# Encoder trunk on 8 cores: four modulation units are computed ahead of the scan, in the weights' raw slots, and the output projection's weights are fetched in the scan

**Trace summary.** One profiled execution on the slowest core, in us unless ns is written; L12 is line 12 of the kernel. 1 busy time (PEld: TensorE's weight loads), 2 busy tenths in 40 slices (PEclk: granted clock), 3 DMA queues, 4 the chain that ended last, 5 costly groups with the idle time before them and its releaser, 6 DMA issues.

```text
span 898.2 us, 23058 instructions; the slowest of 8 cores (892.3 to 898.2 us)
## 1 busy us (share of the span) xinstructions
PE 775.4 (86%) x10022; PEld 603.9 (67%) x10022; DVE 520.3 (58%) x970; ACT 451.2 (50%) x826; POOL 124.9 (14%) x179
## 2 busy tenths in 40 slices
PE   3999987687888788888898999999999768988896
PEld 1699976455566465555577999999887635745553
DVE  0397846344355454543346777776436645689984
ACT  1455432444354444531436655554337545687864
POOL 0000002441423414320000000000002332000000
PEclk9999999889799989978899999999999989999997
DMA  9998441744435536443151655565654543599960
GB/s 272 321 326 250 141 141 41 221 157 142 155 107 200 193 109 204 135 135 118 53 190 47 191 187 187 180 179 172 219 189 167 162 140 116 141 270 306 308 195 12
DMA packets 37828, 156.71 MB, mean 174 GB/s; under 512 B 4448, under 2 KB 6304, under 8 KB 31200
## 3 DMA queue, kind: packets, MB, share of 16 engines
q1 hardware_dynamic: 37728, 155.24, 54.1%
HBM read 154.80 MB, written 0.26 MB: 173 GB/s over the span
## 4 chain that ended last, share of the span: by engine, by line
PE 39%; ACT 9%; DVE 8%; issue 2%; POOLq 0%; POOL 0%; ACTq 0%; DVEq 0%
PE ps L1114 6%; PE ps L1219 5%; PE ps L1155 5%; PE ps L1157 5%; PE ps L1156 5%; ACT split_w L1306 3%; PE ps L1288 3%; PE ps L967 2%; DVE split_w L1709 2%; PE ps L609 1%; ACT squares L1539 1%; ACT conv L1676 1%; PE ps L1250 1%; DVE h_lo L2066 1%; PE ps L797 0%
## 5 line engine op out<-in xcount | busy, mean ns | idle before, releaser
L1709 DVE TENSOR_TENSOR split_w<-raw_w,split_w 128x1024 fp32r<-128x1024 f32 x143 | 175.2, 1238 | 57.4 <-ACT split_w L1306 57.0
L1306 ACT ACTIVATE split_w<-raw_w 128x1024 fp32r<-128x1024 f32 x149 | 155.5, 1052 | 51.0 <-PE ps L1114 30.8
L1155 PE MATMUL ps<-h_hi,split_w 128*128 128x256 f32 x352 | 99.9, 284 | 1.4 <-DVE h_lo L2066 1.3
L1156 PE MATMUL ps<-h_lo,split_w 128*128 128x256 f32 x352 | 99.6, 283 | 0.0
L1157 PE MATMUL ps<-h_hi,split_w 128*128 128x256 f32 x352 | 99.6, 283 | 0.0
L1155 PEld LDWEIGHTS ps<-h_hi,split_w 128*128 128x128 f32 x352 | 67.6, 192 | 1.9 <-DVE h_lo L2066 1.0
L1157 PEld LDWEIGHTS ps<-h_hi,split_w 128*128 128x128 f32 x352 | 67.6, 192 | 0.0
L1156 PEld LDWEIGHTS ps<-h_lo,split_w 128*128 128x128 f32 x352 | 67.6, 192 | 0.0
L1288 PE MATMUL ps<-split_w,ho_hi 128*66 128x512 f32 x176 | 55.8, 398 | 8.8 <-DVE split_w L1709 8.4
L1318 ACT ACTIVATE unit_row<-ps 128x256 f32<-128x256 f32 x48 | 18.3, 382 | 79.8 <-PE ps L609 73.7
L666 PE MATMUL ps<-x_split,split_w 128*128 128x256 f32 x192 | 55.2, 287 | 2.1 <-DVE x_split L1749 2.0
(11 more groups left out here) (308 smaller groups left out, 1636.7 us busy)
## 6 DMA issues: line engine op xcount, KB each, us to landing
late_unit<-in_ada_w SPq DMA_DIRECT2D x40, 1024.0 KB, 5.8
raw_w<-in_up SPq DMA_DIRECT2D x68, 512.0 KB, 4.0
raw_w<-in_down SPq DMA_DIRECT2D x36, 512.0 KB, 4.3
raw_w<-in_proj_w SPq DMA_DIRECT2D x24, 512.0 KB, 11.9
first_unit<-in_ada_w SPq DMA_DIRECT2D x8, 1024.0 KB, 19.7
more_w<-in_up SPq DMA_DIRECT2D x9, 512.0 KB, 6.9
raw_w<-in_rw_o SPq DMA_DIRECT2D x8, 512.0 KB, 3.6
raw_w<-in_at_q SPq DMA_DIRECT2D x6, 512.0 KB, 3.7
```

Of the source, the lines that this page charges most:

```text
L1155: mm(bank(up_bank(t, x)), wh[:, o:o + P], h_hi[:, k], start=(k == 0), stop=False)
L1156: mm(bank(up_bank(t, x)), wh[:, o:o + P], h_lo[:, k], start=False, stop=False)
L1306: A(split_w[:, piece_part[n], 0], raw_slots[raw_slot[n]], ACT.Copy).then_inc(w_hi, 1)
L1709: V.tensor_tensor(split_w[:, piece_part[n], 1], raw_slots[raw_slot[n]], split_w[:, piece_part[n], 0].bitcast(F32), ALU.subtract).then_inc( ...
```

**Timings so far.**

| what | value |
|---|---|
| time, median of 3 runs | 904.25 us (903.32 to 906.32) |
| the profiled execution's own time | 900.03 us |
| its span, slowest core | 898.2 us |
| mean granted TensorE clock, die 0 / die 1 | 0.945 / 0.948 |
| TensorE, VectorE, ScalarE, GpSimd busy | 775.4, 520.3, 451.2, 124.9 us |
| 127.3 to 151.6 us (preparation): TensorE busy, granted clock, GB/s | 16.40 us, 0.93, 98 |
| 151.6 to 180.0 us (stage -1) | 20.51 us, 0.81, 197 |
| 180.0 to 430.0 us (stages 0 to 6) | 207.17 us, 0.90, 149 |
| the 40 late units' matmuls in the scan | 151.7 to 424.9 us |
| fetch of a late unit, issue to landing | 5.8 us median |
| gather, one transfer, issue to landing | 1.8 / 4.1 / 5.6 us (shortest, median, longest) |

**Task.**

```python
def _trunk(x, c, P):
    sc = jax.nn.silu(c)
    for l in range(DEPTH):                       # DEPTH = 2, D = 1024
        mod = sc @ P['ada_w'][l] + P['ada_b'][l] # 1024 x 6144: 24 of the kernel's 48 units for each layer
        sh_m, sc_m, g_m, sh_f, sc_f, g_f = (m[:, None, :] for m in jnp.split(mod, 6, axis=-1))
        h = _rmsnorm(x, ng[0]) * (1 + sc_m) + sh_m
        # layer 0: RWKV-7 mixer (projections, scan over the tokens in two directions, o @ w_o)
        # layer 1: grouped-query attention
        x = x + g_m * _rmsnorm(out, ng[1])
        h = _rmsnorm(x, ng[2]) * (1 + sc_f) + sh_f
        f = _conv_ffn(h, P['ffn_up'][l], P['ffn_conv_w'][l], P['ffn_conv_b'][l], P['ffn_down'][l])
        x = x + g_f * _rmsnorm(f, ng[3])
```

**Change tried.** Units 8 to 11 get buffers of their own in eight of the nine raw slots and are fetched as the last projection pieces leave these. TensorE multiplies them in the preparation of pair 0, among idle products that are cut from 38 to 20, and ScalarE copies them between the first and the second group of exponentials. The 36 units left are spread over the stages as 5, 5, 5, 5, 4, 4, 4, 4; a stage with four has none at level 2. With that, the batches of eight end at other places in the stages, and their columns are multiplied in stages 0, 2, 3 and 5 in place of 1, 3, 4 and 6. The nine pieces that used to lie in the raw slots (the output projection's eight and one more) are fetched in the first two stages of the scan, one behind each unit's fetch.

```diff
--- before.py
+++ after.py
@@ -230,6 +230,9 @@
 
         first_units = [at(u * KT * UNIT, f"first_unit{u}", [P, KT, UNIT]) for u in range(4)]
         first_units += [at(WORK_AT + u * KT * UNIT, f"first_unit{4 + u}", [P, KT, UNIT]) for u in range(4)]
+        EARLY = 4
+        early_slot = (6, 0, 2, 4)
+        early_units = [at(RAW_AT + early_slot[x] * D, f"early_unit{x}", [P, KT, UNIT]) for x in range(EARLY)]
         late_units = [at((2 + s) * KT * UNIT, f"late_unit{s}", [P, KT, UNIT]) for s in range(2)]
 
 
@@ -380,6 +383,7 @@
             "rows_in", "lora_in", "pair_in", "gate_in", "parts_in", "stored"))
         piece_in = [sem(f"piece_in{r}") for r in range(NRAW + NMORE)]
         late_in = [sem(f"late_in{s}") for s in range(2)]
+        early_in = [sem(f"early_in{x}") for x in range(EARLY)]
 
         w_hi, w_lo_pool, w_lo_dve, w_used = (sem(n) for n in ("w_hi", "w_lo_pool", "w_lo_dve", "w_used"))
         c_ready, unit_done, row_out, cols_mm, gains_in = (sem(n) for n in (
@@ -488,12 +492,14 @@
             if u < BATCH:
 
                 return first_units[u], piece_in[u], 16
-            return late_units[u % 2], late_in[u % 2], 16 * ((u - BATCH) // 2 + 1)
+            if u < BATCH + EARLY:
+                return early_units[u - BATCH], early_in[u - BATCH], 16
+            return late_units[u % 2], late_in[u % 2], 16 * ((u - BATCH - EARLY) // 2 + 1)
 
 
         batch_uses = ((0,), (1,), (2, 3), (4,), (5,), (6, 7))
 
-        batch_stage = {1: 1, 3: 2, 4: 3, 6: 4}
+        batch_stage = {0: 1, 2: 2, 3: 3, 5: 4}
         batch_gains = [sum(len(u) for u in batch_uses[:b + 1]) for b in range(len(batch_uses))]
 
         def wait_sum(eng, T):
@@ -507,7 +513,13 @@
         HIGH = dict(scan=0, mlp0=KT, keys=KT + 2, queries=KT + 4, out=KT + 5, mlp1=KT + 7)
         LOW = dict(scan=0, mlp0=KT, keys=KT + 4, queries=KT + 8, out=KT + 9, mlp1=KT + 11)
 
-        stage_units = lambda i: range(BATCH + 5 * (i + 1), BATCH + 5 * (i + 2)) if i < KT - 1 else range(0)
+        stage_counts = (5, 5, 5, 5, 4, 4, 4, 4, 0)
+        stage_units = lambda i: range(BATCH + EARLY + sum(stage_counts[:i + 1]), BATCH + EARLY + sum(stage_counts[:i + 2]))
+
+        def unit_at(i, l):
+
+            levels = range(LEVELS) if stage_counts[i + 1] == LEVELS else (0, 1, 3, 4)[:stage_counts[i + 1]]
+            return stage_units(i)[list(levels).index(l)] if l in levels else None
 
         @block.sync
         def _(sp):
@@ -529,7 +541,7 @@
                 sp.dma_start(raw_slots[raw_slot[n]], sources[n]).then_inc(piece_in[raw_slot[n]], 16)
 
             def load_unit(u):
-                if u >= BATCH + 2:
+                if u >= BATCH + EARLY + 2:
 
                     sp.wait_ge(unit_done, u - 1)
                 where, arrived, _ = unit_place(u)
@@ -563,12 +575,17 @@
             sp.dma_start(pair_cols[:], pair_w[0]).then_inc(pair_in, 16)
             sp.dma_start(gbt[:], gate_w[0]).then_inc(gate_in, 16)
             sp.dma_start(own_ct[:], own_consts).then_inc(own_in, 16)
-            for n in range(NRAW, P_RWO + NRAW):
+            for n in range(NRAW, P_RWO):
                 load(n)
+            for x in range(EARLY):
+                for n in range(P_RWO - NRAW, P_RWO):
+                    if raw_slot[n] in (early_slot[x], early_slot[x] + 1):
+                        wait_lows(sp, n)
+                load_unit(BATCH + x)
 
             sp.wait_ge(w_used, 3 * KT)
-            load_unit(BATCH)
-            load_unit(BATCH + 1)
+            load_unit(BATCH + EARLY)
+            load_unit(BATCH + EARLY + 1)
 
             def load_pair(r):
 
@@ -576,10 +593,14 @@
                 sp.dma_start(pair_cols[:], pair_w[r]).then_inc(pair_in, 16)
 
             load_pair(1)
+            left = iter(range(P_RWO, P_RWO + NRAW))
             for i in range(-1, KT):
                 for x, u in enumerate(stage_units(i)):
                     if u + 2 < UNITS:
                         load_unit(u + 2)
+                    if u < BATCH + EARLY + NRAW:
+                        sp.wait_ge(unit_done, BATCH + EARLY)
+                        load(next(left))
                     if x == 2 and i + 3 < KT:
                         load_pair(i + 3)
                     if u % BATCH == BATCH - 1:
@@ -916,9 +937,8 @@
 
             def late_unit(i, l):
 
-                units = stage_units(i)
-                if l < len(units):
-                    u, r = units[l], i + 2
+                u, r = unit_at(i, l), i + 2
+                if u is not None:
                     if l == 0:
                         pe.wait_ge(bon_in, 2 * r)
                     elif r < KT:
@@ -932,8 +952,8 @@
 
             def unit_taken(i, l):
 
-                if l < len(stage_units(i)):
-                    pe.wait_ge(row_out, stage_units(i)[l] + 1)
+                if unit_at(i, l) is not None:
+                    pe.wait_ge(row_out, unit_at(i, l) + 1)
 
             def columns_taken(i):
 
@@ -944,7 +964,8 @@
                 if i in batch_stage:
                     if i + 2 < KT:
                         pe.wait_ge(evac, 4 * (i + 2) + 4)
-                    pe.wait_ge(var_root, i)
+                    if i:
+                        pe.wait_ge(var_root, i)
                     mod_columns(batch_stage[i], ps[:, 6, 0:BLOCKS])
 
             def gate_rows(z, b):
@@ -1079,7 +1100,13 @@
             key_scales(0)
             lora_decays(0, (2, 3))
             lora_rates(0, (7, 1))
-            idle_products(38, 5)
+            unit(BATCH, 0, 0)
+            unit(BATCH + 1, 4, 0)
+            idle_products(6, 5)
+            for x in range(2, EARLY):
+                pe.wait_ge(row_out, BATCH + x - 1)
+                unit(BATCH + x, (0, 4)[x % 2], 0)
+            idle_products(14, 5)
             for i in range(-1, KT):
                 stage(i)
             meanwhile(KT - 1, 2)
@@ -1435,9 +1462,8 @@
                 last.then_inc(tr_in, 1)
 
             def late_out(i, l):
-                units = stage_units(i)
-                if l < len(units):
-                    unit_out(units[l], 7, UNIT)
+                if unit_at(i, l) is not None:
+                    unit_out(unit_at(i, l), 7, UNIT)
 
             def output_high(b):
                 act.wait_ge(gated, b + 1)
@@ -1512,6 +1538,8 @@
             decays(0, (2, 3), 0)
             rates(0, (7, 1), 2)
             exponentials(0, 0)
+            for x in range(EARLY):
+                unit_out(BATCH + x, (0, 4)[x % 2], 0)
             exponentials(0, 1)
             for i in range(-1, KT):
                 stage(i)
```

**After the run.** New time over old: 1.0145, so slower.

The changed kernel is slower: medians of four executions 918.88 us against 905.29 us of the kernel before, ratio 1.0145 with an interval of 1.008 to 1.021. The forecast was 902.5 us.

What follows compares the result with a forecast made beforehand. The scan's chain of waits was taken to run mostly through TensorE, elsewhere between ScalarE and VectorE. Terms -4.0 - 1.0 + 3.8 + 0.5 = -0.7 us, about -1.7 with another microsecond: 902.5 us, range 898.5 to 907.0.

Steps and rivals of the forecast that it cites:

- The load's allowance, 0.5 us: Stages -1 and 0: nine fetched pieces add half a megabyte to each unit's megabyte; 0.5 us allowed.
- Its argument for the other side: Extra fetches stall stage -1 by 7 us or more, stage 1 costs 2 us: 908 us; slower by over 0.3%, chance 0.20.
- The gather's wait, 3.8 us: Level 4 of stage -1: unit 16 waits for the gather, so the copy of kb slips; 3.8 us added.
- the wait that TensorE felt: Stage 0 loses its gather wait, of which TensorE felt 0.97 us; counted as -1.0 us.
- the next wait: Unit 40's gather wait in stage 5 goes and an equal one comes at unit 24, stage 1; 0 net.
- What it counted as free: Preparation: four added units' matmul groups and copies fit in ScalarE's 4.34 us of idle time; counted 0.
- The gain, 4.0 us: Stages 3 to 6: the level-2 unit of each leaves the chain, 4 x 1.00 = 4.0 us saved.
- The further microsecond: Stages 3 to 6: the mended spacing of the fetches may give another microsecond.

**Why the prediction was wrong.**

**The main cause.** The change fetches nine weight pieces, 4.5 MB, in the first two stages of the scan, where the kernel before fetches them during the projections. That is what costs the time. With the fetches cut to 16 of 1024 columns and all else kept, the changed kernel took 902.96 us, 0.9986 times the kernel before, where with them it takes 1.0145 times: 0.0159 of some 905 us is 14.4 us (by the two intervals, 8 to 21). With nothing but the late fetch added to the kernel before, that kernel took 914.77 us, 1.0125 times (1.0038 to 1.0212).

Inside the trace ScalarE's copy of kb, which ends each stage, serves as a mark. The marks of the end of stages 0 and 6 (us), TensorE's gaps in stages -1 and 0, the time from the entry of one block of TensorE's instructions to the begin of the next one's packet there, and the landing of one transfer of the gather (median, 151 to 230 us), each over the eight cores in one trace:

| | mark 0 | mark 6 | gaps, us | next packet after, us | gather lands after, us |
|---|---|---|---|---|---|
| before the change | 210.7 | 426.0 | 3.1, 1.8 | 2.1 | 4.5 |
| before, with the late fetch alone | 218.0 | 431.6 | 4.4, 3.1 | 3.0 | 6.1 |
| after the change | 226.2 | 438.4 | 8.8, 6.7 | 4.1 | 6.1 |
| after, without the bytes | 216.7 | 428.7 | 6.6, 3.7 | 3.1 | 3.8 |
| the same, and unit 16 in stage 0 in place of stage -1 | 212.4 | 423.8 | 4.5, 4.3 | 3.0 | 3.7 |

(Unit 16 is the first of its batch, and ScalarE copies it only when the gather of the batch ahead has landed.) So by the marks of stage 0, which scatter least (about 1 us), the bytes cost 9.5 us in the changed kernel and 7.3 in the kernel before, and by those of stage 6 (some 2 us) 9.7 and 5.6. (The time goes by the slowest of eight cores and other executions, so its 14.4 us for the bytes are not the same figure as the mean's 9.7.)

**How the bytes act.** They make small and urgent transfers land late. The first path is TensorE's instructions. TensorE stands still inside groups of matmuls, which wait for no semaphore, for the times given as gaps above. After the change each of the 93 gaps of 1.3 us or more from 151 to 430 us ends about 2.4 us after an instruction packet (queue q8) has begun, against a chance of 0.17 for a packet in any one microsecond, and every gap, of whatever length, stands at the border of a block of 256 instructions. The trace fits the Trainium skill, "Runtime: NRT & Kernel Launch", section "Instruction fetch mechanics", in that instructions come in blocks of 16 KiB, 256 instructions, through a transfer queue (here 1.29 MB in 79 packets, 16 KB each). That page's remark that the cost of crossing a block is mostly hidden fits by number and not by time: on each core some 50 borders are crossed from 151 to 430 us, and 19 of them show a gap before the change and 21 after, but these take 24.6 us up to the end of stage 6 before and 34.4 us after. The Trainium skill's "DMA: Bandwidth & Descriptors", section "Queues, rings and completion order", says that each transfer engine takes its queues by turns, a packet at a time, the refill queue among them, which would delay a refill behind weight packets. The q1 packets, which carry the weights, fill 96.5% of the engines around one such refill, and the refills do begin later with the bytes than without (4.1 and 3.1 us after the entry of the block ahead); that they stood in line in between is argued.

The second path is the gather: each of its transfers lands 6.1 us after its issue with the bytes and 3.8 without, and ScalarE's wait for it in stage -1 was 9.5 us and 7.4 without the bytes (10.28 and 6.92 on core 0). The third is the clock: the granted clock of stage 0 is 0.74 on average in place of 0.85 (0.76 and 0.90 on core 0), 0.79 without the bytes, and a unit behind a gap of 2.27 us ran at 1.2 GHz (1.94 us in place of 1.07). The gaps and the waits together are what was measured; how much each would cost alone wasn't separated.

**Half of the gaps are not the bytes' doing.** Of the 10.6 us that the gaps of stages -1 and 0 grow by, 5.4 are there without the bytes. The four early units put 92 more of TensorE's weight loads and matmuls ahead of stage -1 (128 of the units, less 36 of idle products), and that moves the borders of all blocks behind them to other places in the stages. The border that lies in the solver ahead of the third unit of stage -1 in the kernel before (161.02 us on core 0, a gap of 0.23 us; 0.1 us on average) lies inside the second unit after the change, and the gap there is 2.0 us on average without the bytes and 3.2 with them. The prediction didn't price this. What it costs in time was not separated, but with the bytes gone and unit 16 moved the end of stage 0 still came 1.7 us later than before the change.

**The load's allowance, 0.5 us: the step that failed.** The prediction saw half a megabyte added to each unit's megabyte in stages -1 and 0 and allowed 0.5 us for it, with no working. Measured, the term is 9.7 us at the end of stage 6, and 5.6 us where nothing but the late fetch was added to the kernel before. The prediction priced neither the instruction fetch, which shows in the trace of the kernel before as idle time put down to "issue" inside groups, nor the gather behind the bytes, which it took at its old 6.5 to 8 us and which took 10.3. Its argument for the other side did name this load and the later gather, at 908 us, and was still 11 us short.

**Moving the pieces doesn't help.** Fetched in stages 3 to 5, they left stage 0 ending at 215.4 us in place of 226.2 but made those three stages 7.2 us longer (913.86 us, 1.010 times). With unit 16 moved as well the kernel stands level with the one before: 1.0019 times (0.9985 to 1.0053).

**The gather's wait, 3.8 us: right in kind.** The prediction had unit 16 copied at 177 to 178.5 us and the copy of kb 3 to 4 us later. It was copied at 185.48 us and kb came 10.8 us later, because TensorE was already 4.8 us late at unit 15 and the gather itself took longer. What the wait's place alone is worth shows where unit 16 was moved to stage 0: the end of stage 0 came 3.6 us earlier with the pieces fetched in stages 3 to 5, 4.3 without the bytes, and 6.4 with the pieces fetched in stages -1 and 0. The first two are near the term; in the time the first pair differs clearly (1.010 and 1.0019 times) and the second doesn't (0.9986 and 0.9968). In return stage 0 lost the wait that TensorE felt; the prediction took 1.0 us for it from core 0, and the mean of the cores is 2.7 us, now 0.0. And in place of stage 5 (3.5 us of ScalarE) the next wait stands at unit 24 in stage 1 (3.9 us), as said.

**What it counted as free, and was for ScalarE.** The four early units do fit into ScalarE's idle time of 4.34 us: the next exponential starts at 142.62 us, before at 142.74, and the first unit of stage -1 is copied at 153.43 us, before at 153.41.

**The gain, 4.0 us: near in sum, not where it was put.** The prediction took four units of 1.00 us out of stages 3 to 6. From the end of stage 0 to the end of stage 6 the changed kernel takes 212.2 us, 212.0 without the bytes and 211.4 with unit 16 also moved, in place of 215.3: 3.2 to 3.9 us less. But the kernel before with the late fetch alone, from which no unit was taken, also takes 1.7 us less there, so how much the units gave isn't separated. In the changed kernel without the bytes, stages 3 to 5 together take 109.0 us in place of 109.1, though each has lost a unit, and stage 6 takes 31.4 in place of 33.1, and has also lost the columns of a batch to stage 5. TensorE's waits for VectorE grow in stages 4 and 5 (from 2.4 and 1.9 us to 3.1 and 2.9), so the place of a unit was perhaps taken by another wait; that is argued, not shown. The further microsecond that the prediction hoped for from wider spacing of the fetches doesn't show either.

**Left open.** That the early units move the borders of TensorE's blocks is read from the traces. No run moved the borders alone, so what this costs, and whether other places would cost less, wasn't tried.

**What to carry to other kernels.**

Before moving a prefetch into a stage that is bound by a long chain of small instructions, look for idle time inside groups of like matmuls. In this kernel it was instruction fetch, at every 256th instruction of TensorE, and bytes that are moved beside it can stretch it, even where all data arrive in time. So can a change in the number of instructions ahead, which moves the borders. Price added transfers by what else must land in that stretch (instructions, small gathers), not by whether their own consumer waits. And a wait that is moved to the last step of a pipeline stage costs about all that it adds to the idle time there, because the next stage starts from there: ScalarE's wait grew by 3.0, 3.8 and 5.8 us over the 3.6 that it stood idle at this step before, and that cost 3.6, 4.3 and 6.4 us.

**What the runs showed that was not expected.**

- Gaps of 1.3 us or more of TensorE that no semaphore explains: 69 in the scan of the kernel before over eight cores, 93 after; 67 and 93 of them end 1.9 to 2.9 us after an instruction packet began, median 2.4 us.
- All 319 gaps of both kernels that no semaphore explains stand at the border of a block of 256 of TensorE's instructions, and no block is entered sooner than 2.15 us after its packet began.
- Of the growth of these gaps in stages -1 and 0, half (5.4 of 10.6 us) came with the new places of the block borders and half with the bytes.
- The same 512 KB piece lands in 3.6 us when it is fetched beside the projections and in 8.1 us beside the units.
- Cutting 4.5 MB out of 157 MB changes the ratio from 1.0145 to 0.9986, though no piece was ever waited for by its own consumer ahead of stage 7.
